# Sample attention on one Trainium2 core: scores divided anew between TensorE and VectorE, with unread identity products in TensorE's prelude

## The diff under test

Two samples instead of four are scored on VectorE (`ND` 4 to 2), and TensorE scores six: sixteen batches instead of twelve. The queries of VectorE's samples are spread by one product and one copy instead of two. Other samples' pages are loaded early, and the late ones in another order. In TensorE's prelude four groups of eight products of the identity with itself are added, which write a bank that nothing reads at that time.

```diff
-EARLY, LATE = (0, 1, 4, 5), (2, 3, 6, 7)
+EARLY, LATE = (0, 1, 2, 6), (3, 5, 4, 7)
...
-        ND, N0 = 4, NS - 4
+        ND, N0 = 2, NS - 2
...
-        batches = ([("sel", n, b8) for n in (0, 1) for b8 in range(2)] + [("win", n, 0) for n in range(0, NS, 2)]
-                   + [("sel", n, b8) for n in (2, 3) for b8 in range(2)])
-        WIN_DONE = 4 + NS // 2
+        batches = ([("sel", n, b8) for n in (0, 1, 2) for b8 in range(2)] + [("win", n, 0) for n in range(0, NS, 2)]
+                   + [("sel", n, b8) for n in (3, 5, 4) for b8 in range(2)])
+        WIN_DONE = 6 + NS // 2
...
-            for n in LATE[0::2] + LATE[1::2]:
+            for n in LATE:
...
+            warm(k, m, 1, 8)
             for i, c in enumerate((128, 192, 256, 320)):
                 last = m.transpose(k.ps[0:HD, 6, (H + i) * NS:(H + i + 1) * NS], k.tm[0:NS, NC, c:c + HD], k.ident[0:NS, 0:NS])
             last.then_inc(z["tr0"], 1)
+            warm(k, m, 1, 8)
             pe.wait_ge(z["gm"], 1)
...
+            warm(k, m, 1, 8)
             pe.wait_ge(z["q_in"], 1)
...
-            for half in range(2):
-                pe.wait_ge(z["spread"], 1)
-                if half:
-                    pe.wait_ge(z["wide_cp"], 1)
-                m.matmul(B_ps, one[0:HD, :], spread_q[:, 2 * half:2 * half + 2].rearrange("k n h d -> k (n h d)"),
-                         start=True, stop=True).then_inc(z["wide"], 1)
-                keys(half)
+            warm(k, m, 1, 8)
+            pe.wait_ge(z["spread"], 1)
+            m.matmul(B_ps, one[0:HD, :], spread_q[:, :].rearrange("k n h d -> k (n h d)"), start=True, stop=True).then_inc(z["wide"], 1)
+            keys(0)
+            keys(1)
...
-            dots(2, 8)
+            dots(2, 4)
             dve.wait_ge(z["scd"], WIN_DONE)
             first_max(0, w4)
-            dots(8, 9)
             row_max(0)
-            dots(9, 11)
             subtract(0, 1, GW, w4)
-            dots(11, 16)
+            dots(4, 8)
             combine(0, 1)
```

More of the change, by code:

```diff
@@ L2582, in keys_out @@
                 nc.scalar.copy(kT[:, e % 4, :], k.ps[:, 3 + e % 2, :]).then_inc(z["kcp"], 1)
-            for half in range(2):
-                load_win(half)
-                act.wait_ge(z["wide"], half + 1)
-                nc.scalar.copy(wide_q[:, 2 * half:2 * half + 2].rearrange("p n h d -> p (n h d)"), B_ps).then_inc(z["wide_cp"], 1)
+            load_win(0)
+            load_win(1)
+            act.wait_ge(z["wide"], 1)
+            nc.scalar.copy(wide_q[:, :].rearrange("p n h d -> p (n h d)"), B_ps).then_inc(z["wide_cp"], 1)
             keys_out(0)
@@ L2713, in _ @@
             scores(NE - 1)
-            pe.wait_ge(z["wide_cp"], 2)
+            pe.wait_ge(z["wide_cp"], 1)
             pe.wait_ge(z["mask_in"], 1)
@@ L2758, in dots @@
                         wait_pages(dve, n)
-                        dve.wait_ge(z["wide_cp"], i // 2 + 1)
+                        dve.wait_ge(z["wide_cp"], 1)
                     at, tile = pages(k, n)[:, 4 * b4:4 * b4 + 4, 0:HD], prods[:, b4 % 2]
@@ L2846, in _ @@
             v.tensor_tensor(prob[:, 0:c], S_ps[:, 0:c], prob[:, 0:c], ALU.add)
-            v.tensor_tensor(prob[:, c:2 * c], B_ps[:, c:2 * c], part[:, :, :, :].rearrange("p n g h -> p (n g h)"), ALU.add).then_inc(z["added"], 1)
+            v.tensor_tensor(prob[:, c:], B_ps[:, c:], part[:, :, :, :].rearrange("p n g h -> p (n g h)"), ALU.add).then_inc(z["added"], 1)
             dve.wait_ge(z["added"], 2)
```

## The program it belongs to

```python
def nsa_core(q, qpos, kc, vc, ks, vs, kw, vw, kpos, gates):   # n = 8 samples, tq = 1
    s_c = jnp.einsum('nqhd,ncd->nqhc', q, kc) * scale          # 127 compressed keys
    p_c = masked_softmax(s_c, cvalid[None, :, None, :])
    o_c = jnp.einsum('nqhc,ncd->nqhd', p_c, vc)
    ...
    _, idx = lax.top_k(score, n_sel)                           # blocks of 64, chosen from p_c
    ...
    s_s = jnp.einsum('nqhd,nqkd->nqhk', q, ksel) * scale       # keys of the chosen blocks
    p_s = masked_softmax(s_s, smask)
    o_s = jnp.einsum('nqhk,nqkd->nqhd', p_s, vsel)
    ...
    s_w = jnp.einsum('nqhd,nkd->nqhk', q, kw) * scale          # window of 512
    p_w = masked_softmax(s_w, wmask[None, :, None, :])
    o_w = jnp.einsum('nqhk,nkd->nqhd', p_w, vw)
    return gates[..., 0:1] * o_c + gates[..., 1:2] * o_s + gates[..., 2:3] * o_w
```

## The kernel as it stood

| | |
|---|---|
| time, median of three runs | 1848.04 us |
| the profiled execution's own time, and its span | 1843.72 us, 1842.1 us |
| mean granted TensorE clock over the span | 0.937 of full speed |
| TensorE / VectorE / ScalarE / GpSimd busy | 91% / 57% / 34% / 7% |
| sample attention, from its first to its last instruction | 1545.3 to 1640.0 us of the span |

### Profiler output for the unedited kernel

How to read it: one execution, slowest core, us unless ns; L and a number is a source line. 1 busy time by engine, 2 the same in 40 slices (tenths; PEclk the granted TensorE clock), 3 DMA queues, 4 the chain that set the end, 5 groups by cost and what they waited for, 6 DMA issues and landing times. The chain is left out here.

```text
span 1842.1 us, 23431 instructions
## 1 busy us (share of the span) xinstructions
PE 1684.1 (91%) x8390; PEld 1245.5 (68%) x8422; DVE 1058.0 (57%) x2049; ACT 634.2 (34%) x1145; POOL 136.6 (7%) x237
## 2 busy tenths in 40 slices
PE   6799999999999999998588895899999999969998
PEld 1587877877787878784467784444545455858886
DVE  0378766865686568755158686665555542843332
ACT  3324445342634252324043372333333332120110
POOL 3111110000000000000132000000000001100000
PEclk9799999999999999999689995999999997559999
DMA  8537675454545474645373111101000002424331
GB/s 279 184 127 235 209 246 195 155 189 171 195 158 200 171 191 152 218 163 166 89 206 104 31 30 41 48 17 34 12 14 22 0 1 69 133 101 135 126 126 59
DMA packets 142833, 230.28 MB, mean 125 GB/s; under 512 B 14502, under 2 KB 95559, under 8 KB 142278
## 3 DMA queue, kind: packets, MB, share of 16 engines
q1 hardware_dynamic: 114627, 160.72, 27.8%
q0 software_dynamic: 16560, 54.86, 8.2%
q10 hardware_dynamic: 11531, 13.22, 2.3%
HBM read 175.01 MB, written 56.15 MB: 125 GB/s over the span
## 5 line engine op out<-in xcount | busy, mean ns | idle before, releaser
L670 PE MATMUL ps<-h_hi,w_hi 128*128 128x512 f32 x832 | 337.6, 406 | 0.0
L672 PE MATMUL ps<-h_lo,w_hi 128*128 128x512 f32 x832 | 325.9, 392 | 0.0
L671 PE MATMUL ps<-h_hi,w_lo 128*128 128x512 f32 x832 | 325.4, 391 | 0.0
L2326 PE MATMUL ps<-pT,values 128*65 128x512 f32 x412 | 210.8, 594 | 1.0
L2390 ACT ACTIVATE pT<-ps 128x512 f32<-128x512 f32 x206 | 123.0, 597 | 257.1 <-PE ps L2313 157.2
L2471 DVE TENSOR_REDUCE part_max<-ps 128x1 f32<-128x512 f32 (+3 forms) x211 | 140.7, 676 | 109.0 <-PE ps L2348 51.0
L1061 DVE SCALAR_TENSOR_TENSOR c_acc<-c_u,par,c_acc 128x512 f32<-128x512 f32 x240 | 180.2, 751 | 7.0
L670 PEld LDWEIGHTS ps<-h_hi,w_hi 128*128 128x128 f32 x832 | 157.1, 189 | 36.0 <-issue 6.4
L672 PEld LDWEIGHTS ps<-h_lo,w_hi 128*128 128x128 f32 x832 | 156.7, 188 | 33.9
L671 PEld LDWEIGHTS ps<-h_hi,w_lo 128*128 128x128 f32 x832 | 157.2, 189 | 32.7 <-issue 2.9
L2974 PE MATMUL ps<-w_out_hi,y_hi 128*128 128x512 f32 (+1 forms) x272 | 107.8, 396 | 10.5 <-DVE w_out_lo L2994 10.5
(11 more groups left out here) (638 smaller groups left out, 2927.0 us busy)
## 6 DMA issues: line engine op xcount, KB each, us to landing
w_hi<-split_weights SPq DMA_DIRECT2D x78, 512.0 KB, 3.8
w_lo<-split_weights SPq DMA_DIRECT2D x78, 512.0 KB, 4.7
w_raw<-in_w_in SPq DMA_DIRECT2D x26, 512.0 KB, 4.6
split_weights<-w_hi POOLq DMA_DIRECT2D x26, 512.0 KB, 5.6
split_weights<-w_lo POOLq DMA_DIRECT2D x26, 512.0 KB, 6.4
x_in<-in_x_prompt SPq DMA_DIRECT2D x4, 2048.0 KB, 11.0
tm<-in_x_prompt SPq DMA_DIRECT2D x16, 512.0 KB, 4.7
out_y_prompt<-y_out SPq DMA_DIRECT2D x16, 512.0 KB, 2.9
```

The lines of the kernel that those rows point to most:

```text
L670: m.matmul(out, w_hi[:, b, kk, :], hh[:, kk, :], start=(kk == 0), stop=False)
L671: m.matmul(out, w_lo[:, b, kk, :], hh[:, kk, :], start=False, stop=False)
L672: return m.matmul(out, w_hi[:, b, kk, :], hl[:, kk, :], start=False, stop=(kk == KT - 1))
L2326: m.matmul(k.ps[0:VW, 5 + b, :], k.va[:, t, b, :], pT[:, i % NPT].rearrange("p h q -> p (h q)"), start=first, stop=end).then_inc(z["pv_don ...
```

## On the chip

Change in run time: +0.6%.

The changed kernel takes 1858.14 us (median of four runs, 1856.09 to 1858.81) against 1847.67 us (median of four for the kernel before): ratio 1.006, 95% interval 1.0044 to 1.0076, that is 8 to 14 us slower. The forecast was 1840 us, faster.

What follows compares the result with a forecast made beforehand. TensorE alone was to bound the stage, all hanging on its clock: gains of 7, 3 and 2.7 us less 4 gave about 9 us, last values unchanged, so 8 to 9 us faster: 1840 us, range 1828 to 1862.

Steps and rivals of the forecast that it cites:

- the strongest way to the other side: Sample attention: clock falls back once identity products end, twelve batches take 44 us, about 1862 us; chance of slower 0.30.
- VectorE gives up 20 us of dots, so TensorE alone sets the end: Before the second softmax: eight dots of 2.4 us leave VectorE, about 20 us, so TensorE alone ends last.
- A batch costs 3.7 us at the low clock, four batches 15: TensorE's added batches: 1.98 us keys and 1.88 scores, slightly overlapping; four cost 15 us were the clock unchanged.
- The identity products lift the clock: TensorE's prelude: the first groups of identity products raise the clock, as sixteen did at the choice of blocks.
- The products cost 8 us, half in waits that stood there anyway, so the batches start 4 us later: Prelude: 32 products cost about 8 us, half in existing waits, so the first batches come some 4 us later.
- If the clock then holds, a batch takes 1.9 us and the twelve take 23: Batches behind the prelude: at the held clock twelve take 23 us where eight took 30, 7 us gained.
- the precedent: Start of the choice of blocks: sixteen identity products took 5.21 us, with the clock at 1.00 behind them.
- Mask products and window values give 3 us more at the high clock: Behind the batches, before the window's combine: mask products and window values gain 3 us more if the clock holds.
- Behind the window's combine TensorE idles, the clock falls, and the last values cost their 17 us: Stage's end: TensorE idles 6 to 7 us, the clock falls, the last values cost 17 us as before.

## Review

### Why the prediction was wrong

The direction was wrong; the case that happened is the one that the prediction gave as the strongest way to the other side (clock back to half, about 1862 us; measured 1858.14). That total came close in part by luck: it counted the later batches as starting 4 us late, and in the first profile they started 2.7 us early, and it counted 44 us for twelve of them, which took 46.0.

The main cause: the change puts four more batches on TensorE, which now ends last in the stage, and they run at 1.2 GHz. From the fifth batch to the mask products the stage takes 46.0 us instead of 32.4, 13.6 more, and two smaller gains of 2.7 and 2.6 us leave the stage 8.4 us longer in the first profile (another execution of the same kernel shows 13.5 longer). The new split without the identity products took 1853.49 us against 1846.37, so the split carries about 7 us of the loss; the products add 4 to 5. That the clock is the price was tested too: with four identity products put into each of the twelve later batches these ran at 1.00 in the profile, and the kernel took 1848.58 us, 9.6 less than the change, though the products themselves cost about 1.0 us a batch.

Point by point:

- "VectorE gives up 20 us of dots, so TensorE alone sets the end." Right: VectorE's last dot ended 9 us ahead of the window's combine, where it had been the last to end before.
- "A batch costs 3.7 us at the low clock, four batches 15." Right: 1.98 and 1.88 us again, and the four cost 13.6 after what the first of them gained.
- "The identity products lift the clock." Right: up at 1552.8 us of the span, 3 us into them. With the products alone added to the kernel before, the clock rose too, 6.1 us into the stage, where it had been 0.50 throughout. But with the new split it also rose without any products, 8.7 us into the stage; why is not shown.
- "The products cost 8 us, half in waits that stood there anyway, so the batches start 4 us later." Too little, and the waits were not there: in the kernel before TensorE was idle for only 0.07 us between its first instruction of the stage and the first keys. The products took 9.6 us of TensorE's time together, the first keys start at 12.8 us of the stage, and at 6.4 both before and in the new split without products. Of these 6.4 us the clock gave 2.0 back by the fifth batch, which starts at 22.0 us with the products and at 17.6 without. With the products taken out the changed kernel was 4 to 5 us faster. The sum also had no term for the first four batches: in the first profile they ran at 1.00, and the fifth began 2.7 us earlier than before; in the other the clock fell in the second batch, and the fifth began 1.1 us later than before.
- "If the clock then holds, a batch takes 1.9 us and the twelve take 23." This is the step that failed, in its condition: products ahead of the batches were taken to lift the clock for all that follows. In the changed kernel it held for 20.5 us and fell 23.5 us into the stage, just behind the fifth batch's keys, and 19.2 us into it in the other profile; the mean clock of all eight executions, 0.934 to 0.938 at 1856.1 to 1859.2 us, shows none that held it (the executions of the other kernels that did had 0.943 or more). The price was about right: where the clock held, a batch took 2.0 us, and with sixteen products once more, ahead of the seventh batch, eight of ten executions took 1842 to 1848 us; with eight products in the compressed softmax four of ten took 1839 to 1844, about the time forecast. The choice of blocks, an earlier stage taken as the precedent, has such products in every step; here they stand only ahead of the batches, and with four in each later batch all ten executions had the higher mean clock, 0.946 to 0.951.
- "Mask products and window values give 3 us more at the high clock." Not tested by the change. In the profile with the sixteen products, the two together took 5.1 us instead of 6.3: the mask products were 0.9 us shorter, and the clock fell in the values.
- "Behind the window's combine TensorE idles, the clock falls, and the last values cost their 17 us." Right in the price: VectorE waits 18.18 us for them before and after. The idle time is not what lowered the clock: it was at 0.50 already, and in the profile with the sixteen products it fell at 1607.1 us, with TensorE busy for the whole microsecond and 3.7 us ahead of its idle time.

By the Trainium skill (TensorE: Matmul & The Clock Gate, What's actually happening) the slow clock is the default and activity releases it. The traces agree for the products, 3.0 and 5.6 us into them in the two profiles of the changed kernel, but not for the kernel before, where the clock stayed at 0.50 over 56 us with TensorE busy for 55.93 of them. The Trainium skill (the same page, HAM oscillation — how this bites in real kernels; HAM is the monitor that sets the clock) puts the fall down to idle gaps; here the measurement differs, since with eight products in the softmax the clock fell while TensorE was busy 4.00 of 4.00 us and 1.00 of the next.

What stays open is why the same batches keep the high clock in one execution (21.5 us up to the mask products in the profile with the sixteen products) and lose it in another (6.2 us behind the last product, with fourteen among the first batches). In the profiles where it fell ahead of the mask products, it first did so at 15.5 to 32.9 us of the stage. The Trainium skill says (the same page, What's actually happening) that the chip watches activity in windows that run freely and don't start with the kernel, and that the moment of the rise varies by 500 ns either way for it. Here two profiles of one kernel have the rise 2.5 us apart and the fall 4.3 us, which is more, and no run shows such a window, so this does not settle it.

### What to carry to other kernels

Before work is moved to TensorE, price it at the clock that the stage shows for that very mix of instructions, not at the one that filler ahead of it may give: here the low clock was the case in all eight executions, and four batches cost 13.6 us. Filler is not free, and its place decides how surely it works: four products in each later batch gave the higher mean clock in ten executions of ten and cost a third of the batch; sixteen once, ahead of the seventh batch, in eight of ten; eight in the softmax in four of ten; fourteen among the first batches in none of six. None of them made the new split clearly faster than the kernel before. Where one program's executions fall into two groups, list their mean clocks before explaining the medians.

### What the runs showed of the hardware that was not expected

- TensorE's busy time does not tell its clock. Ten microseconds of the same batches, 10.00 busy, ran at 0.50 in the changed kernel and at 1.00 behind the sixteen products.
- The clock fell with no idle time before it: with eight products in the softmax, 4.00 us of 4.00 busy at 1.00, then 0.72 in the next microsecond, also fully busy, and 0.50 from there on.
- Eight identity products cost 3.46 us at the start of the stage, 3.0 us of it at the low clock, and 2.05 us at the high one.
